# Three feed-forward units in step behind the second norm, and data combinations on GpSimd

### What does this kernel compute?

```python
x = x + gt_a * rmsnorm_2(mix @ w_out[l], g_post_attn[l])
h = rmsnorm_2(x, g_pre_ffn[l]) * (1.0 + sc_f) + sh_f
f = (jax.nn.silu(h @ w_gate[l]) * (h @ w_up[l])) @ w_down[l]
x = x + gt_f * rmsnorm_2(f, g_post_ffn[l])
```

### Which lines change?

Units 0, 1 and 2 are computed in step with the normed tiles, with unit 2 in the second buffer and its output in bank 2; the normed tiles rotate through three banks instead of four. Unit 3 is split into PAIRH and PAIRL, the buffer of unit 1, in two halves: the first after unit 1 has used its first half, the second after unit 1 is done. Three of the four differences of the data go from VectorE, where each was one operation of 128x2048 elements, to GpSimd, tile by tile (128x256); GpSimd also issues the stores of x3. One token sum is added on VectorE in place of four matmuls on TensorE. The second looped weight pair is loaded after unit 3, not after unit 1. Some semaphores are shared (`rope_v` and `lam_v` become `prm_v`).

```diff
+SCALED_AT = {1: (5, 7), 3: (7, 9), 6: (9, 11), 8: (11, 13), 10: (13, 16)}
-    XBANK = (2, 3, 4, 6)
+    XBANK = (3, 4, 6)
+    UPBANK = (1, 5)
 # SyncE
                 sp.wait_ge(lo_ready, U_FFN + 3 + k)
                 sp.dma_start(RAWS[0][:, k, :], w_units[U_FFN + 2 * PLAIN + k]).then_inc(pair_loaded[0], 16)
-            sp.wait_ge(out_done, O_FFN + 2)
+            sp.wait_ge(out_done, O_FFN + 4)
 # GpSimd
             for t in range(DT):
                 gp.wait_ge(u_ready, t + 1)
                 gp.tensor_tensor(BB[:, t, :], BB[:, t, :], RES[:, t, :], ALU.add).then_inc(x3_ready, 1)
+                if t % 4 == 3:
+                    gp.wait_ge(x3_ready, t + 1)
+                    gp.dma_start(x3_d[:, t - 3:t + 1, :], BB[:, t - 3:t + 1, :]).then_inc(x3_saved, 16)
+                if t >= FULL_K:
+                    k = t - FULL_K
+                    gp.wait_ge(x_copied, k + 1)
+                    ins = gp.tensor_tensor(RES[:, k, LO], RES[:, k, LO], RES[:, k, HI], ALU.subtract)
+            ins.then_inc(t_sum, 1)
+            gp.drain()
+            for k in range(FULL_K):
+                gp.wait_ge(x_copied, FULL_K + k + 1)
+                ins = gp.tensor_tensor(RES[:, k, HI], RES[:, k, HI], RES[:, FULL_K + k, HI], ALU.subtract)
+                if k == FULL_K - 1:
+                    ins.then_inc(t_sum, 1)
+                gp.drain()
+                ins = gp.tensor_tensor(RES[:, FULL_K + k, HI], RES[:, FULL_K + k, HI], RES[:, k, LO], ALU.add)
+            ins.then_inc(t_sum, 1)
 # ScalarE
+            act.wait_ge(raw_loaded[0], 16 * (U_FFN // 2 + 2))
+            act.activation(WH[:, 1, :], RAW[:, 0, :], ACT.Copy).then_inc(hi_ready, 1)
+            def fourth_hi(h):
+                part = slice(h * D // 2, (h + 1) * D // 2)
+                if h:
+                    act.wait_ge(out_done, O_FFN + 2)
+                else:
+                    act.wait_ge(raw_loaded[1], 16 * (U_FFN // 2 + 2))
+                    act.wait_ge(half_used, 2)
+                act.activation(PAIRH[:, part], RAW[:, 1, part], ACT.Copy).then_inc(hi_ready if h else half_hi, 1)
...
-            plain_silu(0)
-            third_hi(act, U_FFN + 2, 2, 1)
-            act.wait_ge(saved, 80)
+            act.wait_ge(x3_saved, 64)
             act.wait_ge(t_sum, 1)
             act.activation(TA[:, 0, :, 0:HALF_S], RES[:, 0:FULL_K, 0:HALF_S], ACT.Copy).then_inc(t_hi, 1)
-            prep_hi(U_FFN // 2 + 1, 1)
             act.wait_ge(t_sum, 2)
             for t in range(FULL_K):
                 ins = act.activation(TA[:, 1, t, 0:HALF_S], RES[:, t, HALF_S:S], ACT.Identity, bias=DS[:, t:t + 1])
             ins.then_inc(t_hi, 1)
+            plain_silu(0)
+            fourth_hi(1)
             plain_silu(1)
 # TensorE
-            pair(U_FFN, O_FFN, X_FFN, True)
-            third(U_FFN + 2, O_FFN + 2, 3, 2, X_FFN)
-            unit(U_FFN + 3, 1, O_FFN + 3, [FULL], 3, 4, X_FFN)
+            for k in range(TILES + LAG):
+                if k < TILES:
+                    paired(0, k, U_FFN, X_FFN, own=True)
+                if k >= LAG:
+                    ins = paired(1, k - LAG, U_FFN, X_FFN, own=True)
+                    if k - LAG == TILES // 2 - 1:
+                        ins.then_inc(half_used, 1)
+                    if k == LAG:
+                        pe.wait_ge(half_lo, 5)
+                    if k - LAG == TILES // 2:
+                        pe.wait_ge(lo_ready, U_FFN + 3)
+                    ins = product(WH[:, 1, :], WL[:, 1, :], 2, k - LAG)
+            ins.then_inc(out_done, 1)
+
+            pe.wait_ge(half_lo, 6)
+            for k in range(TILES):
+                if k == TILES // 2:
+                    pe.wait_ge(lo_ready, U_FFN + 4)
+                ins = product(PAIRH, PAIRL, UPBANK[1], k)
+            ins.then_inc(out_done, 1)
 # VectorE, in the loop over the normed tiles
                     v.wait_ge(x3_ready, t + 1)
+                    if t >= 1:
+                        v.wait_ge(xh_ready, X_FFN + t)
...
-                if t in (1, 3, 5):
-                    scaled_by_row(t + 6, t + 8)
-                if t == 7:
-                    scaled_by_row(13, 16)
...
+                if t in SCALED_AT:
+                    scaled_by_row(*SCALED_AT[t])
+                if t == 4:
+                    home_lo(WH[:, 1, :], WL[:, 1, :], RAW[:, 0, :], 1, U_FFN + 3)
+            home_lo(PAIRH, PAIRL, RAW[:, 1, :], 0, 4)
 # VectorE, behind it
-            v.tensor_tensor(RES[:, a, lo], RES[:, a, lo], RES[:, a, hi], ALU.subtract).then_inc(t_sum, 1)
-            third_lo(U_FFN + 2, 2, 1)
...
-            v.tensor_tensor(RES[:, a, hi], RES[:, a, hi], RES[:, b, hi], ALU.subtract).then_inc(t_sum, 1)
-            plain_hidden(0)
             v.wait_ge(t_hi, 1)
             v.tensor_tensor(TA[:, 0, :, hi], RES[:, a, lo], f32(TA[:, 0, :, lo]), ALU.subtract).then_inc(t_lo, 1)
-            prep_lo(U_FFN + 3, 1)
-            v.tensor_tensor(RES[:, b, hi], RES[:, b, hi], RES[:, a, lo], ALU.add).then_inc(t_sum, 1)
+            v.wait_ge(t_sum, 3)
             v.drain()
             v.tensor_tensor(RES[:, a, lo], RES[:, b, lo], RES[:, b, hi], ALU.subtract).then_inc(t_sum, 1)
+            plain_hidden(0)
+            home_lo(PAIRH, PAIRL, RAW[:, 1, :], 1, U_FFN + 4)
```

More of the change, by code:

```diff
@@ L105 @@
 LAG = 1
+SCALED_AT = {1: (5, 7), 3: (7, 9), 6: (9, 11), 8: (11, 13), 10: (13, 16)}
+PRM_ROPE = 4
 U_LAST, O_LAST = U_QKV + 42, O_QKV + 42
@@ L293, in build @@
     PAIRH, PAIRL = at("PAIRH", 48 * K, [P, D], FP32R), at("PAIRL", 56 * K, [P, D], FP32R)
-    XBANK = (2, 3, 4, 6)
+    XBANK = (3, 4, 6)
+    UPBANK = (1, 5)
+    A, B, LO, HI = slice(0, FULL_K), slice(FULL_K, DT), slice(0, HALF_S), slice(HALF_S, S)
     RAWS = [RAW, at("RAW1", 48 * K, [P, 2, TILES * P])]
@@ L405, in build @@
         sig_ready, sig_used, ple_loaded = sem("sig_ready"), sem("sig_used"), sem("ple_loaded")
-        saved, misc_loaded, rope_v, rope_a, lam_v, lam_a = (
-            sem(n) for n in ("saved", "misc_loaded", "rope_v", "rope_a", "lam_v", "lam_a"))
+        saved, misc_loaded = sem("saved"), sem("misc_loaded")
+        x_copied, x3_saved = sem("x_copied"), sem("x3_saved")
         rope_ready, vt_ready, vtr_done, vs_ready, qk_done = (
@@ L756, in block_sum4 @@
                 gp.dma_start(A12[:, :], WSUM[:, :], accum_op=ALU.add).then_inc(later_sums, 16)
-            gp.wait_ge(saved, 80)
+            gp.wait_ge(x3_saved, 64)
             for buf in range(2):
@@ L1196, in rope_sines @@
             def rope_sines(k):
-                act.wait_ge(rope_v, k + 1)
+                act.wait_ge(prm_v, PRM_ROPE + k + 1)
                 act.activation(RT[:, 3 + 2 * k, :], RT[:, 1, :], ACT.Sin)
-                act.activation(RT[:, 2 + 2 * k, :], RT[:, 1, :], ACT.Sin, scale=0.5).then_inc(rope_a, 1)
+                act.activation(RT[:, 2 + 2 * k, :], RT[:, 1, :], ACT.Sin, scale=0.5).then_inc(prm_a, 1)
             for n in range(DT):
@@ L1205, in _ @@
                 if n == 6:
-                    act.wait_ge(lam_v, 1)
-                    act.activation(SM1[:, 18:20], SM1[:, 16:18], ACT.Exp).then_inc(lam_a, 1)
-                    act.wait_ge(rope_v, 3)
+                    act.wait_ge(prm_v, PRM_ROPE + 4)
+                    act.activation(SM1[:, 18:20], SM1[:, 16:18], ACT.Exp).then_inc(prm_a, 1)
+                    act.wait_ge(prm_v, PRM_ROPE + 3)
                     act.dma_start(rope_d, RT[:, 2:6, :]).then_inc(rope_saved, 16)
@@ L1283, in _, with x_copy @@
                .then_inc(sd_ready, 1)
-            def x_copied(t):
+            act.wait_ge(raw_loaded[0], 16 * (U_FFN // 2 + 2))
+            act.activation(WH[:, 1, :], RAW[:, 0, :], ACT.Copy).then_inc(hi_ready, 1)
+            def x_copy(t):
                 act.wait_ge(x_ready, X_FFN + t + 1)
-                act.activation(RES[:, t, :], PS[:, XBANK[t % 4], :], ACT.Copy)
+                act.activation(RES[:, t, :], PS[:, XBANK[t % 3], :], ACT.Copy).then_inc(x_copied, 1)
+            def fourth_hi(h):
[6 more added lines that the diff above has]
+                act.activation(PAIRH[:, part], RAW[:, 1, part], ACT.Copy).then_inc(hi_ready if h else half_hi, 1)
             act.wait_ge(mean_ready, 1)
@@ L1293, in _ @@
                 act.wait_ge(x_freed, DT + t + 1)
-                act.activation(XH[:, t, :], PS[:, XBANK[t % 4], :], ACT.Identity,
+                act.activation(XH[:, t, :], PS[:, XBANK[t % 3], :], ACT.Identity,
                                bias=MOD[:, 3 * DT + t:3 * DT + t + 1]).then_inc(xh_ready, 1)
                 if t >= 1:
[L1297 to L1302, removed]
+                    x_copy(t - 1)
+                if t == 13:
+                    fourth_hi(0)
+            x_copy(DT - 1)
             act.activation(SPARE, ONES[:, 0:1], ACT.Silu)
@@ L1457, in _ @@
             ins.then_inc(t_hi, 1)
+            act.wait_ge(t_lo, 2)
+            act.activation(TB[:, :, HALF_S:S], RES[:, 0:FULL_K, 0:HALF_S], ACT.Copy).then_inc(t_hi, 1)
             act.wait_ge(pair_loaded[0], 32)
```

(85 more changed lines are left out.)

### What did one profiled run look like?

How to read it: one execution, slowest core, us unless ns; L and a number is a source line. 1 busy time by engine, 2 the same in 40 slices (tenths; PEclk the granted TensorE clock), 3 DMA queues, 4 the chain that set the end, 5 groups by cost and what they waited for, 6 DMA issues and landing times.

```text
span 3034.7 us, 41372 instructions
## 1 busy us (share of the span) xinstructions
PE 3009.9 (99%) x15348; PEld 2528.4 (83%) x15348; DVE 2269.6 (75%) x2837; ACT 1244.1 (41%) x1593; POOL 362.6 (12%) x524
## 2 busy tenths in 40 slices
PE   8999999999999999999999999999999999999998
PEld 6888887888888888888888788888888888888887
DVE  6766646868887666777765788888888888888875
ACT  5233352213234333444442454444444444344433
POOL 0211100111110111001000200000000000011123
PEclk9999999999999999999999999999999999999999
DMA  5444353876765444344342256666666666577774
GB/s 189 144 130 138 121 205 119 331 269 221 267 232 197 167 166 166 125 160 166 126 153 97 111 177 180 177 176 180 174 170 175 168 174 180 184 228 228 228 228 159
DMA packets 120797, 544.95 MB, mean 180 GB/s; under 512 B 22304, under 2 KB 22576, under 8 KB 80880
## 3 DMA queue, kind: packets, MB, share of 16 engines
q1 hardware_dynamic: 63856, 321.15, 29.8%
q0 software_dynamic: 53232, 195.38, 23.5%
q10 hardware_dynamic: 3600, 26.98, 2.3%
HBM read 434.13 MB, written 37.76 MB: 155 GB/s over the span
## 4 chain that ended last, share of the span: by engine, by line
PE 98%; DVE 2%; DMA 0%; ACT 0%; issue 0%; DVEq 0%; ACTq 0%
PE PS L1983 18%; PE PS L1539 16%; PE PS L1541 15%; PE PS L1540 15%; PE PS L1986 9%; PE PS L2050 3%; PE PS L2053 3%; PE PS L2052 3%; PE PS L2018 1%; PE PS L2020 1%; PE PS L2019 1%; PE PS L1852 1%; PE PS L1592 1%; PE PS L1594 1%; PE PS L1593 1%; PE PS L1840 1%
## 5 line engine op out<-in xcount | busy, mean ns | idle before, releaser
L1539 PE MATMUL PS<-XHL,WH 128*128 128x512 f32 x1952 | 765.6, 392 | 0.3 <-DVE BB L2550 0.3
L1541 PE MATMUL PS<-XHL,WL 128*128 128x512 f32 x1952 | 760.0, 389 | 0.0
L1540 PE MATMUL PS<-XHL,WH 128*128 128x512 f32 x1952 | 759.7, 389 | 0.0
L982 ACT ACTIVATE WH<-RAW 128x2048 fp32r<-128x2048 f32 x137 | 262.0, 1913 | 472.3 <-PE PS L1541 470.6
L1539 PEld LDWEIGHTS PS<-XHL,WH 128*128 128x128 f32 x1952 | 366.3, 188 | 83.0 <-issue 5.7
L1541 PEld LDWEIGHTS PS<-XHL,WL 128*128 128x128 f32 x1952 | 366.4, 188 | 77.1
L1540 PEld LDWEIGHTS PS<-XHL,WH 128*128 128x128 f32 x1952 | 366.5, 188 | 74.9 <-issue 0.2
L2069 DVE TENSOR_TENSOR WL<-RAW,WH 128x2048 fp32r<-128x2048 f32 x136 | 311.0, 2287 | 85.1 <-ACT WH L982 85.0
L1327 ACT ACTIVATE QH<-RAW 128x1024 fp32r<-128x1024 f32 x210 | 222.3, 1059 | 251.8 <-PE PS L1986 245.0
L1983 PE MATMUL PS<-XHL,QH 128*128 128x512 f32 x1008 | 316.6, 395 | 0.0
L2923 DVE TENSOR_TENSOR QL<-RAW,QH 128x1024 fp32r<-128x1024 f32 x210 | 256.6, 1223 | 58.1 <-ACT QH L1327 58.1
(11 more groups left out here) (442 smaller groups left out, 5267.3 us busy)
## 6 DMA issues: line engine op xcount, KB each, us to landing
RAW<-w_units_dram SPq DMA_DIRECT2D x228, 1024.0 KB, 5.0
ADA<-w_ada_dram POOLq DMA_DIRECT2D x112, 512.0 KB, 5.7
ADAQ<-w_ada_dram POOLq DMA_DIRECT2D x80, 512.0 KB, 5.6
A<-w_units_dram SPq DMA_DIRECT2D x32, 1024.0 KB, 7.8
SUM<-RAW POOLq DMA_DIRECT2D x42, 512.0 KB, 4.6
RAW<-SUM POOLq DMA_DIRECT2D x42, 512.0 KB, 4.5
FRAW<-f_dram SPq DMA_DIRECT2D x4, 2048.0 KB, 13.3
A<-A POOLq DMA_DIRECT2D x8, 1024.0 KB, 7.9
```

The lines of the kernel that those rows point to most:

```text
L982: act.activation(WH[:, slot, :], RAW[:, slot, :], ACT.Copy).then_inc(hi_ready, 1)
L1539: pe.matmul(PS[:, bank, :], wh, rh[:, x, :], start=k == 0, stop=False)
L1540: pe.matmul(PS[:, bank, :], wh, rl[:, x, :], start=False, stop=False)
L1541: ins = pe.matmul(PS[:, bank, :], wl, rh[:, x, :], start=False, stop=k == n - 1)
```

### How long did it take before?

| what | value |
|---|---|
| median of three runs | 3036.52 us (3036.43 to 3036.95) |
| the profiled execution | 3036.39 us, span 3034.7 us |
| TensorE busy (PE) | 3009.9 us, 99% of the span |
| VectorE busy (DVE) | 2269.6 us, 75% |
| ScalarE busy (ACT) | 1244.1 us, 41% |
| GpSimd busy (POOL) | 362.6 us, 12% |
| ScalarE copy of half a weight unit, 128x1024 | 1052 ns |
| granted TensorE clock, mean | 0.999 |

### Did it help?

The kernel now needs 0.51% more time.

The changed kernel takes 3052.3 us (median of 8 runs, 3051.02 to 3052.9) against 3036.47 us: ratio 1.0051, 95% interval 1.0040 to 1.0062, 15.8 us slower.

The account below looks back on a forecast made before the run. TensorE was taken to bound nearly all of the touched stretch; gains before the late second sum still left the first looped product 2.5 us late, moving the end equally: 3039.0 us, range 3034.0 to 3043.5.

Parts of the forecast that it names:

- when the second sum is ready: GpSimd's data combinations: 16 additions, first 8 small ones, then 8 pairs, at 0.65 us for half the columns; ready near 1761 us.
- What hangs on the sum: After the second sum: ScalarE's TA tiles (3.3 us), silu, fourth unit's second half, VectorE's half (1.22), then the load (5.0).
- the end moves by as much as the first looped product: From the first looped product on, the loop keeps TensorE full; that product starts near 1774.6 us, 2.5 us late.
- Three units in step: Normed tiles: 144 matmuls instead of 96 hide them, about 2.5 of 4.7 us back; third unit ends near 1758.2 us.

### Why was the prediction wrong?

- **Main cause.** The three data combinations on GpSimd cost most of the 15.8 us, because what TensorE needs next stands behind them. With the three combinations alone put back on VectorE, as large operations, the kernel took 3042.5 us instead of 3052.3: 9.8 of the 15.8 us. In the changed kernel the second sum was ready only at 1769.5 us. TensorE stood still for 11.6 us in the middle of unit 3 and started the first looped product at 1782.98 us instead of 1771.95. The forecast was 2.5 us slower, and it gave a loss of over 0.2% a chance of 0.13.
- **The step that failed first: when the second sum is ready.** The prediction put it near 1761 us, from 0.65 us for each small operation of GpSimd; it was 8.5 us later. Three terms were wrong. A drain of GpSimd in front of the pairs waited 5.2 us, until a 1 MB store that GpSimd had issued just before had landed; this was not foreseen at all, and with the stores issued by ScalarE the gap was 0.35 us and the kernel took 3047.9 us. One small operation took 2.88 us instead of 0.74 beside a large VectorE operation. And the other small operations came about every 0.79 us, which is some 2 us more over the 15 up to the second sum.
- **What hangs on the sum was read rightly.** That the second half of unit 3's weights waits behind the sums on ScalarE, and the load of looped weights behind it, was forecast. The pieces had the forecast lengths: TA tiles 3.30 us, the VectorE half 1.24, the load 4.85. From the second sum to the first looped product it was 13.5 us, where 13.6 were forecast. This order was not the only thing that made the sum count: with that split put ahead of the sums unit 3 no longer waited, but the first looped product then waited 11.2 us for the sums themselves, and the kernel took 3048.6 us. With this and the stores on ScalarE together it took 3043.1 us.
- **The step that failed second: the end moves by as much as the first looped product.** That product moved by 11.0 us, and the end by 15.6 in the profiled executions. The rest arose inside the first looped pair. The second weight pair, now loaded after unit 3, went out at 1782.73 us, just in front of the DMA that adds a partial sum, issued at 1784.37; the prediction had no term for this. That DMA took 9.84 us. TensorE then waited 2.3 us for the low part made from this sum, and 0.3 and 0.9 us more before the next pair. In the changed kernel and its five variants this sum was slow (8.8 to 10.9 us) where the load went out 0.6 to 3.0 us ahead of it, and quick (4.6 us) where that was 6.2 us or more. No run moved the load alone.
- **The clock was left out.** After the wait of 11.6 us TensorE restarted at half its clock (0.50 of full, 1.2 of 2.4 GHz), and the 24 matmuls left of unit 3 took about 7.1 us instead of some 5.6. That did not set the time there: TensorE then still waited 0.28 us for the first looped weights. Where the long wait stood in front of the loop instead, the half clock added to the time: with the split ahead of the sums and the stores on ScalarE, the first 20 looped matmuls took 6.1 us instead of 3.5.
- **What held.** Three units in step did hide the tiles: waits for tiles fell from 4.7 to 2.1 us where 2.5 us were expected back, the first unit started 0.6 us earlier, and the three units ended near 1758.4 us (forecast 1758.2). These gains are real and small beside the loss. Whether they would have shown in the time stays open. With the sums on VectorE and unit 3's split first, the kernel still took 3040.5 us, 4.2 us over before: TensorE waited 4.8 us for the first looped weights, which the change had put behind part of TC on VectorE and behind TB on ScalarE, and restarted at half clock. No run put that order back.

### What carries over to other kernels?

Before an operation is moved to a slower, idle engine, list what waits for its result in the program order of the other engines: here a weight split that needs none of the sums stood behind them, so a string of cheap operations stopped TensorE in the middle of a unit. Moving the split ahead gave 3.7 of the 15.8 us, moving the sums back 9.8, since the looped products need the sums too. Look twice at a drain of GpSimd shortly behind a DMA that GpSimd issued: here it waited 5.2 us, until the store had landed. And a load moved to a later point should be checked against the DMAs that then run beside it.

### What did the runs show of the hardware?

**GpSimd's drain waited for a DMA of its own.** The gap of 5.20 us behind the first drain ended at 1755.65 us; ScalarE's wait for the landing of the same store ended at 1755.30. With unit 3's split ahead of the sums, and the stores still on GpSimd, these two were 1755.03 and 1754.68 us. Where no drain stood behind such a store, GpSimd went on at once: the one before it was issued at 1740.36 us, and the next operation began at 1740.96. With the stores on ScalarE the gap was 0.35 us; no store was under way at that drain, but the last one, issued by ScalarE at 1751.57 and landed by 1755.42, did not hold the drains of the pairs beside it, which left gaps of 0.14 us.

**GpSimd and VectorE hold one another up on SBUF.** Instructions of the changed kernel in time order, 1750 to 1765 us (start, length, engine, line, operation):

```profile
1749.70 0.75 POOL L713 TENSOR_TENSOR RES<-RES 128x256 f32<-128x256 f32 x1
1749.99 0.76 DVE L2968 SCALAR_TENSOR_TENSOR PS<-BB,SM,PS 128x512 f32<-128x512 f32 x1 [0.68 <-ACT XHL L1328]
...
1757.25 2.29 DVE L3130 TENSOR_TENSOR TA<-RES,TA 128x2048 fp32r<-128x2048 f32 x1 [3.86 <-ACT TA L1475]
1757.26 2.88 POOL L718 TENSOR_TENSOR RES<-RES 128x256 f32<-128x256 f32 x1
1760.28 0.74 POOL L722 TENSOR_TENSOR RES<-RES 128x256 f32<-128x256 f32 x1
```

Beside VectorE's operation with one input in PSUM (L2968) GpSimd's took its usual 0.75 us; beside the one with both inputs in SBUF (L3130, 2.29 us) it took 2.88, about the length of VectorE's operation more. The other way round it shows too: with the stores on ScalarE, the same VectorE operation took 2.55 us where a GpSimd operation was under way when it began. The Trainium skill, "SBUF — State Buffer", section "Who interferes with whom", says that a VectorE instruction with two SBUF inputs contends with a GpSimd instruction that reads SBUF. The trace agrees, with these lengths.

**After a long wait TensorE worked at half its clock.** TensorE of the changed kernel by stretch (length, busy time, granted clock, DMA):

```profile
1763.90:1768.00 4.10, 0.06 (x1) 1.00 0.00 0
1768.00:1772.00 4.00, 0.00 (x0) 0.54 0.00 0
1775.50:1778.00 2.50, 2.43 (x6) 0.50 0.43 147
1778.00:1780.50 2.50, 2.50 (x12) 0.89 0.65 275
1780.50:1783.00 2.50, 2.22 (x11) 1.00 0.00 0
```

TensorE stood still from about 1763.9 to 1775.57 us. The granted clock was 1.00 in the first stretch of the wait, 0.54 in the second, 0.50 when the work began again, and 1.00 from 1780.5 us on. The waits of 4.8, 6.3, 6.8 and 11.2 us in the other runs were followed by a clock of 0.50 too. A wait of about 3 us came out both ways. With the sums on VectorE the matmuls behind the wait in unit 3 ran at 1.00. With the stores on ScalarE those behind a wait inside the first looped pair ran at 0.50, and a pair of them took 1.18 us instead of 0.72 or so:

```profile
1792.70 1.18 PE L2012 MATMUL PS<-TC,QH 128*128 128x512 f32 x2 [2.92 <-DVE QL L2993]
```

So some waits cost more than their length, and the length alone did not tell which.
